# Attention bias as a factor on the exponentials instead of a matmul into the scores

**Profiler page.** How to read it: one execution, slowest core, us unless ns; L and a number is a source line. 1 busy time by engine, 2 the same in 40 slices (tenths; PEclk the granted TensorE clock), 3 DMA queues, 4 the chain that set the end, 5 groups by cost and what they waited for, 6 DMA issues and landing times.

```text
span 3336.1 us, 58668 instructions; the slowest of 8 cores (3321.1 to 3336.1 us)
## 1 busy us (share of the span) xinstructions
PE 3099.3 (93%) x18298; PEld 1532.7 (46%) x18298; DVE 1615.6 (48%) x2422; ACT 1464.2 (44%) x2671; POOL 853.0 (26%) x1467
## 2 busy tenths in 40 slices
PE   4269999999999999999999999999999999999984
PEld 1134545444444545444454545445454544445442
DVE  3236354544646455544646455553645455453432
ACT  3226345263625536263534526263534626363331
POOL 4233123141223213141222213131322313132121
PEclk8689999999999999999999999999999999999995
DMA  9999964555556364554546364555646365454946
GB/s 141 137 155 192 188 205 126 185 183 169 168 158 196 118 213 135 169 190 152 190 150 201 118 206 149 168 177 155 197 143 206 126 190 167 158 183 124 272 148 216
DMA packets 199192, 569.44 MB, mean 171 GB/s; under 512 B 23592, under 2 KB 62064, under 8 KB 198896
## 3 DMA queue, kind: packets, MB, share of 16 engines
q1 hardware_dynamic: 124928, 436.84, 43.8%
q0 software_dynamic: 72656, 128.03, 15.8%
q10 hardware_dynamic: 1312, 0.81, 0.1%
HBM read 549.29 MB, written 68.24 MB: 185 GB/s over the span
## 4 chain that ended last, share of the span: by engine, by line
PE 86%; DMA 4%; another core or an unknown queue 3%; issue 2%; DVE 1%; ACT 1%; POOL 1%; SPq 0%; DVEq 0%; ACTq 0%; POOLq 0%
PE psF L611 36%; PE psF L627 17%; PE psM L645 12%; PE psM L764 7%; PE psM L657 4%; PE psM L695 3%; DMA fw<-wsc 2%; PE psM L594 2%; PE psO L723 2%; PE psM L699 1%; DMA wsc<-w_in 1%; PE psM L666 1%; DVE X L1144 1%; DMA mw<-wsc 1%
## 5 line engine op out<-in xcount | busy, mean ns | idle before, releaser
L611 PE MATMUL psF<-ffnT,fw 128*128 128x512 bf16 (+1 forms) x5984 | 1318.5, 371 | 25.8 <-DMA fw<-wsc 20.0
L611 PEld LDWEIGHTS psF<-ffnT,fw 128*128 128x128 bf16 x5984 | 563.2, 99 | 651.0 <-issue 35.3
L627 PE MATMUL psF<-fw,hT 128*128 128x512 bf16 (+1 forms) x2860 | 662.1, 383 | 14.8 <-DMA fw<-wsc 13.8
L645 PE MATMUL psM<-actT,mw 128*128 128x512 bf16 (+1 forms) x2176 | 499.2, 374 | 23.6 <-DMA mw<-wsc 19.8
L627 PEld LDWEIGHTS psF<-fw,hT 128*128 128x128 bf16 (+1 forms) x2860 | 277.2, 99 | 327.9 <-issue 30.4
L807 ACT ACTIVATE scr<-psF 128x512 f32<-128x512 f32 (+1 forms) x374 | 214.0, 572 | 439.7 <-PE psF L611 437.9
L1013 DVE SCALAR_TENSOR_TENSOR hT<-scr,psF 128x512 bf16<-128x512 f32 (+1 forms) x374 | 246.9, 660 | 242.7 <-PE psF L611 208.5
L1009 DVE SCALAR_TENSOR_TENSOR scr<-scr,psF 128x512 f32<-128x512 f32 (+1 forms) x374 | 244.8, 654 | 213.1 <-ACT scr L807 212.9
L645 PEld LDWEIGHTS psM<-actT,mw 128*128 128x128 bf16 x2176 | 207.9, 99 | 278.5 <-issue 40.9
L926 ACT ACTIVATE pT<-psM 128x512 bf16<-128x512 f32 x464 | 252.5, 595 | 158.9 <-PE psM L699 129.7
L1208 POOL TENSOR_SCALAR st<-st 128x1 f32<-128x1 f32 (+1 forms) x195 | 52.0, 267 | 891.7 <-ACT xsb L815 336.9
(11 more groups left out here) (151 smaller groups left out, 3278.1 us busy)
## 6 DMA issues: line engine op xcount, KB each, us to landing
fw<-wsc SPq DMA_DIRECT2D x544, 512.0 KB, 5.2
mw<-wsc SPq DMA_DIRECT2D x248, 512.0 KB, 5.3
y_prompt<-X POOLq DMA_DIRECT2D x64, 512.0 KB, 7.1
tmp<-x_prompt POOLq DMA_DIRECT2D x56, 512.0 KB, 6.2
X<-x_prompt POOLq DMA_DIRECT2D x56, 512.0 KB, 5.4
fw<-wsc SPq DMA_DIRECT2D x34, 256.0 KB, 6.2
wsc<-w_in POOLq DMA_DIRECT2D x12, 512.0 KB, 62.0
wsc<-w_gate POOLq DMA_DIRECT2D x11, 512.0 KB, 53.8
```

What stands on the lines that cost most here:

```text
L611: i = pe.matmul(psF[t][:, TS], lhsT=wv[:, f % 2, k, :], rhs=ffnT[:, k, TS], start=(k == 0), stop=(k == 7))
L627: i = pe.matmul(psF[t][0:nr, :], lhsT=hT[:, kf, b * 128:b * 128 + nr], rhs=wv[:, kf % 4, :], start=(kf == 0), stop=(kf == NF - 1))
L645: i = pe.matmul(psM[t][:, TS], lhsT=wv[:, m % 2, k, :], rhs=actT[:, k, TS], start=(k == 0), stop=(k == 7))
```

**Timings so far.**

| | before |
|---|---|
| time, median of 3 runs | 3335.93 us (3332.09 to 3343.75) |
| the profiled execution's own time | 3337.59 us |
| its span, slowest core | 3336.1 us (other cores from 3321.1) |
| granted TensorE clock, cores | 0.972 to 0.975 of full speed |
| TensorE busy | 3099.3 us, 93% |
| VectorE busy | 1615.6 us, 48% |
| ScalarE busy | 1464.2 us, 44% |
| GpSimd busy | 853.0 us, 26% |
| chain that ended last: TensorE | 86% |
| chain that ended last: DMA / VectorE / ScalarE | 4% / 1% / 1% |

**Computes.**

```python
dist = jnp.arange(CHUNK)[:, None] + pad - jnp.arange(BAND)[None, :]
bias = table[:, jnp.clip(dist, -MAX_REL, MAX_REL) + MAX_REL]
s = jnp.einsum('bqhd,bkhd->bhqk', qb, kb).astype(jnp.float32) * scale + bias
valid = jnp.arange(BAND) >= pad - c * CHUNK
s = jnp.where(valid[None, None, None, :], s, -1e30)
p = jax.nn.softmax(s, axis=-1).astype(vb.dtype)
out = jnp.einsum('bhqk,bkhd->bqhd', p, vb)
```

**Patch.** A table of factors, exp(bias), is made once in the place of the bias tables: four matmuls with the reversed identity and four exponentials that write back to biasT. The prompt tiles, and the sample tile's cached keys, have no bias matmul any more; VectorE multiplies the exponentials of the two newest key blocks by the factors in place, and the values matmuls of those units wait for that. The order of a group's key blocks changes from 0, 1, 2, 3, 4 to 4, 0, 1, 3, 2 (rounds 4, 0, 1 and 3, 2). The sample tile's newest keys keep their bias matmuls.

```diff
@@ units_of
-                kbs = [kb for kb in range(5) if 4 * T["t"] + m - 4 + kb >= 0]
+                old = [kb for kb in range(3) if 4 * T["t"] + m - 4 + kb >= 0]
+                near = [kb for kb in (4, 3) if 4 * T["t"] + m - 4 + kb >= 0]
+                kbs = near[:1] + old[:2] + near[1:] + old[2:] if len(old) > 1 else near + old
@@ build
+    near = {}
+    for p, T in enumerate(tiles):
+        for u, (m, hg, kb, _, _) in enumerate(units[p]):
+            if T["kind"] == "p" and kb >= 3 or T["kind"] == "s" and m < NS and kb == 3:
+                near[p, u] = len(near) + 1
@@ TensorE, feed_forward
+                    if j == 0 and f == 0:
+                        pe.wait_ge(a_fac, 4)
@@ TensorE, scores
-                    kbi = {3: 0, 4: 1}.get(kb)
-                    bias = None if kbi is None else biasT[:, kbi, hg * 4:hg * 4 + 4, :]
+                    bias = None
...
-                    bias = biasT[:, 0, hg * 4:hg * 4 + 4, 0:16] if kb == 3 else None
+                    bias = None
@@ TensorE, values
-                wait_taken(pe, ("s", p, u))
+                if (p, u) in near:
+                    pe.wait_ge(d_near, near[p, u])
+                else:
+                    wait_taken(pe, ("s", p, u))
@@ TensorE, once, ahead of slot 33 of the first tile
+            def factors():
+                pe.wait_ge(g_mask, 1)
+                for i in range(4):
+                    pe.matmul(psF[i][:], lhsT=turned[:], rhs=biasT[:, i // 2, i % 2 * 4:i % 2 * 4 + 4, :], start=True,
+                              stop=True).then_inc(p_fac, 1)
@@ ScalarE, at the same slot
+            def factors():
+                for i in range(4):
+                    a.wait_ge(p_fac, i + 1)
+                    a.activation(out=biasT[:, i // 2, i % 2 * 4:i % 2 * 4 + 4, :],
+                                 in_=psF[i][:].rearrange("p (j q) -> p j q", j=4), func=AF.Exp, scale=0.125).then_inc(a_fac, 1)
@@ VectorE
+            def weigh(p, T, u):
+                if (p, u) not in near:
+                    return
+                m, hg, kb, _, _ = units[p][u]
+                wait_taken(v, ("s", p, u))
+                if near[p, u] == 1:
+                    v.wait_ge(a_fac, 4)
+                U = UN[p] + u
+                if T["kind"] == "p":
+                    w, f = pT[:, U % 4, :], biasT[:, kb - 3, hg * 4:hg * 4 + 4, :].rearrange("p j q -> p (j q)")
+                else:
+                    w = pT[:, U % 4, 0:256].rearrange("p (j q) -> p j q", j=4)[:, :, m * 16:m * 16 + 16]
+                    f = biasT[:, 0, hg * 4:hg * 4 + 4, 0:16]
+                v.tensor_tensor(out=w, in0=w, in1=f, op=ALU.mult).then_inc(d_near, 1)
...
-                        elif kind == "att" and x[0]:
-                            for u in rounds[p][x[0] - 1]:
-                                finish(p, T, u)
+                        elif kind == "att":
+                            if x[0]:
+                                for u in rounds[p][x[0] - 1]:
+                                    finish(p, T, u)
+                            for u in rounds[p][x[0]]:
+                                weigh(p, T, u)
```

More of the change, by code:

```diff
@@ L500, in build @@
         m_taken = [sem("m_taken%d" % i) for i in range(3)]
-        p_pv, p_dn = sem("p_pv"), sem("p_dn")
+        p_pv, p_dn, p_fac, a_fac, d_near = sem("p_pv"), sem("p_dn"), sem("p_fac"), sem("a_fac"), sem("d_near")
         a_sq1, a_ucb, a_gsq, a_e1, a_e2, a_tg, a_sqrt, a_sqA, a_sq2, a_tanh, a_sq3, a_cv = (
@@ L726, in values @@
                 i.then_inc(p_pv, 1)
+            def factors():
[3 more added lines that the diff above has]
+                              stop=True).then_inc(p_fac, 1)
             def attention(p, T, i):
                 if i == 0:
-                    pe.wait_ge(g_mask, 1)
                     for c in range(4):
@@ L772, in _ @@
                         feed_forward(p - 1, s)
+                    if (p, s) == (0, 33):
+                        factors()
                     for kind, *a in mix(p, s):
```

**Estimate beforehand.** The prediction took TensorE to bound the kernel where the change acts. It summed 3336 - 50 (bias matmuls) + 5 (VectorE late) + 1 (factor table) = 3292 us, and predicted 3291 us, range 3276 to 3318.

**Effect.** Slower: a run takes 0.52% more time than it did.

The changed kernel takes 3355.78 us (median of five runs, 3354.55 lowest) against 3340.97 us for the kernel before (also five) on the same chips. The ratio is 1.0052, 95% interval 1.0039 to 1.0064: by the ratio it is slower by about 17 us, where 45 us less had been forecast. One run of the changed kernel, 3501.03 us with one die at a clock of 0.915, is left out of the ratio.

What follows compares the result with a forecast made beforehand.

Steps and rivals of the forecast that it cites:

- TensorE bounds the kernel and leaving work out there pays nearly one for one: Whole kernel: TensorE over 90% busy from the fourth slice, 86% of the chain of waits; removed work shortens time nearly one for one.
- 234 matmuls at 0.215 us: Bias matmuls removed, except the first tile's 14, where TensorE waits for weights anyway: 50 us gained.
- The duration of the multiply, at most 0.69 us: Added 128x512 multiplies on VectorE: 0.69 us each as a bound, from an f32 row; 177 us more on an engine 48% busy.
- That one exponential and one multiply fit ahead of the values matmuls: Attention rounds: exponential of 0.6 and multiply of 0.69 fit into 1.85 us before the values matmuls, if VectorE is in time.
- I allow 5 us: First rounds of a tile, where two scans of 1.43 us and their multiplies queue on VectorE: lateness costs 5 us in all.
- The four factor matmuls and their exponentials, about 1 us at the start: Making the factor table: runs once, at the slow start, and adds about 1 us.
- The way to the other side: VectorE's fixed order makes it late in most of 232 prompt rounds, 0.3 us each, 70 us, giving 3356; chance of slower 0.06.

**Why the prediction was wrong.**

The prediction gave 3291 us (3292 by its sum), 45 us less than before; measured were about 17 us more. The main cause: VectorE takes its steps in one fixed order, and the new multiplies entered that order among steps which TensorE waits for. That cost about 49 us in the 14 full stages (a stage is the 66 slots in which one tile's mixing and the feed-forward of the tile before it are done), against 37 us that leaving out the bias matmuls gave. With the multiplies left out altogether (the attention then has no bias) the kernel ran at 0.9893 of the kernel before; with multiplies in the same places that nobody waits for, at 1.0013; with TensorE waiting for them, which is the change, at 1.0052. So about 40 us come from the multiplies and their waits standing in VectorE's queue, and 13 us from TensorE's own wait for their results (the differences of the ratios, times 3341 us; by their intervals either is uncertain by 6 or 7 us). In the 14 full stages it is 35 and 14 us.

**TensorE bounds the kernel and leaving work out there pays nearly one for one: half right.** The prediction took 234 matmuls at 0.215 us, 50 us. Without multiplies the kernel was 36 us faster, and in the 14 full stages 36.9 us of 47 us came. In some attention slots TensorE waits for another engine whichever way, and a matmul less there only makes the wait longer. In slot 41 of a sequence's last tile its wait for the scaled attention rows (yab), first before the change and then without bias matmuls and multiplies, is

```profile
1504.89 0.38 PE L748 MATMUL psM<-ident,yab 128*128 128x128 bf16 x4 [0.57 <-DVE yab L1135]
```

```profile
1503.35 0.38 PE L762 MATMUL psM<-ident,yab 128*128 128x128 bf16 x4 [1.44 <-DVE yab L1175]
```

and the slot grew from 3.84 to 4.27 us though two matmuls of 0.215 us had left it; why the rows come later there, no run shows. Other slots have a wait in both kernels, as one of 0.39 us for a PSUM bank that the residual still holds: moving one bias matmul of each pair into the slot ahead, where there often was such a wait, with nothing else changed, gave a ratio of 0.9979. The premise was also read a little high: TensorE is busy over 90% from the fourth slice on in all but the last two slices, not all but the last.

**The duration of the multiply, at most 0.69 us: right in the median.** It is 0.425 us, though the slowest took 1.21 us; 8 of the 256 are narrow ones of 64 columns, which the prediction counted as wide. The Trainium skill says in "VectorE: DVE Perf Modes", section "What auto-detection actually checks", that an operation whose tensors are all 16-bit with unit step takes a faster mode; this trace agrees, with 0.425 us for 512 bf16 columns beside 0.69 us for 512 float columns. That one exponential and one multiply fit ahead of the values matmuls held where VectorE was free: with the normalisation and the multiply moved ahead of the gated products, the multiply ended 0.5 us before they started (1301.24 and 0.42 us, against 1302.17).

**"I allow 5 us" for VectorE being late in the first rounds of a tile: the step that failed.** The multiplies cost 49 us in the 14 full stages, ten times that. The place was named rightly in part: 33 us of the 49 arise in slots 37 to 39, behind the two scans (28.6 of them in slot 38), but 16 us arise in slots 41 to 50, where the prediction had put nothing. There are three reasons. The first is told apart by the run in which nobody waits for the multiplies: there they cost 14.5 us in slots 38 and 39 and 20.7 us in slots 41 to 50. The second and third are read from timelines, and the third is borne out by the run with other places.

First, the direct wait. The values matmuls of the fourth attention round (slot 38) wait for a multiply that stands behind the second scan and the feed-forward's two gated products. It made that slot 1.5 us longer in ordinary and last tiles (ordinary are those that are neither first nor last of a sequence). With that one multiply moved ahead of the gated products and nothing else, slot 38 of ordinary tiles fell back from 4.13 to 2.64 us.

Second, a multiply that has to wait holds up whatever is behind it. The prediction counted only the multiply's work. The timelines of the changed kernel and then of the kernel before, in slots 35 and 36 of a sequence's first tile:

```profile
1680.69 0.42 DVE L1169 TENSOR_TENSOR ya<-psO,st 128x256 f32<-128x256 f32 x1
1680.88 1.28 ACT L945 ACT_TABLE_LOAD   x1
...
1682.17 0.60 ACT L945 ACTIVATE pT<-psM 128x512 bf16<-128x512 f32 x1
...
1682.87 0.43 DVE L1154 TENSOR_TENSOR pT<-pT,biasT 128x512 bf16<-128x512 bf16 x1 [1.76 <-ACT pT L945]
1683.22 0.68 DVE L1105 TENSOR_TENSOR tmp<-tmp 128x512 f32<-128x512 f32 x1
```

```profile
1672.29 0.42 DVE L1126 TENSOR_TENSOR ya<-psO,st 128x256 f32<-128x256 f32 x1
1672.48 1.28 ACT L926 ACT_TABLE_LOAD   x1
1672.63 0.68 DVE L1078 TENSOR_TENSOR tmp<-tmp 128x512 f32<-128x512 f32 x1
```

Before, the product ahead of the first scan started 0.34 us after the normalisation had (1672.63 after 1672.29). Now VectorE stands for 1.76 us at the head of its queue, as ScalarE loads its exponential table first, and the same product starts 2.5 us after the normalisation (1683.22 after 1680.69). Over the whole kernel VectorE stood 211 us in front of multiplies in this way; most of it must be harmless, as all multiplies together cost only some 50 us. Here both scans, the normalisation that frees psO (the PSUM bank that the values matmuls write) and the next multiplies slide with it. No run kept the multiplies and took only this waiting away, so its share isn't measured by itself; in the 14 full stages slots 34 to 40 of the three first tiles, where this waiting and what follows it lie, cost 16 us in all, and nearly as much when nobody waits for the multiplies (14 us). The Trainium skill states in "PSUM — Partial Sum Buffer", section "Engine vs sequencer instructions", that VectorE's queue is strictly first in, first out; the trace agrees: the product did not pass the waiting multiply.

What follows three slots later, first in the timeline and then by stretches (TensorE busy, weight loads, VectorE, ScalarE, GpSimd; then the granted clock, DMA share, GB/s):

```profile
1693.28 0.75 DVE L1154 TENSOR_TENSOR pT<-pT,biasT 128x512 bf16<-128x512 bf16 x2
1693.84 0.72 PE L734 MATMUL psO<-vext,pT 128*128 128x65 bf16 x8 [3.23 <-DVE pT L1154]
...
1695.63 2.60 PE L620 MATMUL psF<-ffnT,fw 128*128 128x512 bf16 x8
```

```profile
1690.00:1694.00 4.00, 0.78 (x7) 0.29 (x5) 3.62 (x8) 0.60 (x1) 3.21 (x3) 0.96 0.89 291
1694.00:1698.00 4.00, 4.00 (x22) 2.17 (x21) 2.08 (x6) 1.57 (x3) 0.08 (x1) 0.62 0.14 54
```

TensorE stands for 3.23 us, and in the next 4 us it is granted 0.62 of its clock, in part the lower of its two levels, 1.2 GHz: eight feed-forward matmuls take 2.60 us instead of 1.89. Before the change no core had its clock lowered between 450 and 3100 us; with it each had, for 14 to 24 us, so at most half of that is lost. The Trainium skill says in "TensorE: Matmul & The Clock Gate", section "What's actually happening", that the throttled state is the default and activity releases it; the trace agrees, as the lower clock follows the gap.

Third, the multiply stands ahead of short steps that lead to TensorE by several engines. In the changed kernel at slots 39 to 42 of an ordinary tile:

```profile
1310.35 0.42 DVE L1154 TENSOR_TENSOR pT<-pT,biasT 128x512 bf16<-128x512 bf16 x1 [0.66 <-ACT pT L945]
1310.69 0.15 DVE L1137 SCALAR_TENSOR_TENSOR st<-psM,st 128x4 f32<-128x4 f32 x1
1311.00 1.05 POOL L1337 TENSOR_TENSOR st<-st,cst 128x4 f32<-128x4 f32 x1 [4.44 <-DVE st L1137]
...
1314.65 0.48 DVE L1178 TENSOR_SCALAR yab<-ya,st 128x512 bf16<-128x512 f32 x1 [1.25 <-POOL st L1352]
...
1315.39 0.38 PE L765 MATMUL psM<-ident,yab 128*128 128x128 bf16 x4 [0.29 <-DVE yab L1178]
...
1316.51 0.42 DVE L1154 TENSOR_TENSOR pT<-pT,biasT 128x512 bf16<-128x512 bf16 x1
1316.85 0.68 DVE L1067 TENSOR_TENSOR actT<-psM,gains 128x512 bf16<-128x512 bf16 x1
...
1317.78 1.02 PE L781 MATMUL psM<-mw,gbuf 128*128 128x512 bf16 x4 [0.28 <-DVE actT L1067]
```

and without the multiplies, the same steps with no wait of TensorE:

```profile
1307.55 0.39 PE L762 MATMUL psM<-ident,yab 128*128 128x128 bf16 x4
...
1308.38 0.68 DVE L1064 TENSOR_TENSOR actT<-psM,gains 128x512 bf16<-128x512 bf16 x1
...
1309.50 1.03 PE L778 MATMUL psM<-mw,gbuf 128*128 128x512 bf16 x4
```

The multiply of slot 39 stands ahead of a sum (L1137) from which GpSimd makes the scale that yab, and so TensorE in slot 41, waits for; the multiply at 1316.51 stands ahead of actT, which TensorE waits for in slot 42. They cost 0.46 us in slot 41 and 0.44 us in slot 42, and this stays when TensorE doesn't wait for the multiplies. With the multiply behind those steps it is 0.11 us each.

**The four factor matmuls and their exponentials, about 1 us at the start: not contradicted.** TensorE waited 26.8 us for the table ahead of these matmuls, but in a stretch in which it had stood for weights before as well: its longest wait for them fell from 50.2 to 20.2 us, and the matmul behind it started 1.8 us later.

**The way to the other side, VectorE late in most of the 232 prompt rounds, each held by 0.3 us, 3356 us in all: near in kind, wrong in form.** It named the late steps in VectorE's one fixed order. Most rounds are not held at all, though: TensorE waited for a multiply 23 times, and the loss is some long waits and what follows them. That the kernel came out at its 3356 us is luck: it set 70 us of loss against 50 us of gain, where the kernel had some 53 against 36.

How much hangs on the places alone: with the same multiplies and waits, and only slots 37, 39, 41, 45 and 49 of VectorE's queue put in another order, the kernel ran at 0.9967 of the kernel before (0.9935 to 0.9999) instead of 1.0052, about 28 us less. Moving the multiply of slot 37 only, without the normalisation, left it at 1.0045.

Left open: 21 us of the 49 stay with the new places, half of them in slots 34 to 40 of the three first tiles and a third in slots 41 to 50 of last tiles, and no run tells place from work for them. 7.8 us of the change's 20 us at the end of a middle core lie outside the 14 full stages: 5.6 us are in the stage of the sample tile, where in the changed kernel single slots vary by up to 4.4 us from core to core. The first feed-forward starts 5 us later in the median, but the cores of either kernel differ by 9 us there, at the start of stage 2 the medians are 0.6 us apart, and in every experiment this time was 4 to 12 us above the kernel before, the one without factor matmuls among them. How much the lowered clock costs by itself wasn't isolated: it is at most 7 to 12 us a core, half of the stretches of 14 to 24 us.

**What to carry to other kernels.**

Moving work from the full engine to a half-idle one is paid in queue order, not in busy share: look up which step stands behind the new one in that queue, whether the new one has to wait at the queue's head, and which engine waits for the steps behind it. Put the new step behind short steps that other engines wait for and ahead of long ones that none does; here that was worth 28 us of 49. Work taken off the full engine pays only in the slots where that engine doesn't wait for another one anyway (here 37 us of 47). An added wait of some 3 us on TensorE was followed by a stretch at the lower clock.

**What the hardware showed beside.**

A multiply with both operands in SBUF can be slowed while GpSimd works: the 163 multiplies that overlap no GpSimd computation take 0.41 us in the mean and never over 0.43. Of the 93 others 64 take no more than 0.45 us either, but 29 take over 0.6 us, and up to 1.21 us (from the trace records of the kernel after, slowest core). All 29 overlap the two wide GpSimd operations that follow a scan (L1330 and L1331). One such pair, from its timeline:

```profile
1686.36 1.04 POOL L1330 TENSOR_TENSOR y<-tmp 128x512 bf16<-128x512 f32 x1 [0.16 <-DVE tmp L1115]
1686.69 0.99 DVE L1154 TENSOR_TENSOR pT<-pT,biasT 128x512 bf16<-128x512 bf16 x1
```

The Trainium skill says in "SBUF — State Buffer", section "Who interferes with whom", that a VectorE instruction with two SBUF inputs contends with GpSimd instructions that read SBUF; the trace agrees for these 29, but 11 other multiplies began and ended while L1331, which reads SBUF as well, was on record, and took 0.41 to 0.42 us, so overlap as recorded (GpSimd's records are rough) doesn't always slow a multiply; there the measurement decides. The slow ones fall in the very rounds where VectorE is late: in slot 38 of an ordinary tile the multiply took 0.82 us, and 0.42 us where it was moved ahead of the gated products.
